# adaLN loads taken by TensorE in pairs, every second step

## What was changed

TensorE takes two adaLN loads behind each other where it took one: in the main loop the loads l and l + 1 in every step with an even number counted from step 18, between its two units (in step 18 itself behind the second unit), and none in the other steps; in the first stage two half loads behind every second unit in place of one behind each. The order and the conditions of the loads are as before.

```diff
         def supers_at(l):
 
-            first, last = l + ADA_LEAD * (l > L_LOOP), l + ADA_LEAD
-            return [A_SUPER + i - L_LOOP for i in range(first, last + 1) if i < L_LAST_ADA - LATE_ADA]
+            pair = range(l - L_LOOP, l - L_LOOP + 2) if (l - L_LOOP) % 2 == 0 else ()
+            return [A_SUPER + i for i in pair if i < L_LAST_ADA - LATE_ADA - L_LOOP]
...
                     if n == 8:
                         mod_block(b + 1)
-                    if n < 8:
+                    if n < 8 and n % 2:
+                        ada_block(b + 1, n - 1)
                         ada_block(b + 1, n)
...
                 unit(l, 0)
-                for a in supers_at(l)[:1]:
-                    ada_super(a)
+                if l > L_LOOP:
+                    for a in supers_at(l):
+                        ada_super(a)
...
                 unit(l, 1)
-                for a in supers_at(l)[1:]:
-                    ada_super(a)
+                if l == L_LOOP:
+                    for a in supers_at(l):
+                        ada_super(a)
```

## The computation

```python
def _adaln(cvec, w_ada, b_ada):                  # w_ada: 2048 x 12288
    mod = jax.nn.silu(cvec) @ w_ada + b_ada
    return jnp.split(mod, N_MOD, axis=-1)        # sh1, sc1, ga1, sh2, sc2, ga2
...
h = _modulate(xp, norm1_g[l], sh1c, sc1c)
u_f, q, k, v, g_a, g_b = _project(h, w_in[l], b_in[l])        # h @ w_in: 2048 x 8192
na = _ctx_self_attention(q, k, v)                             # latents: neighbourhood attention
xp = xp + ga1c * _merge(u_f, na, g_a, g_b, w_fourier[l], w_na_o[l], w_out[l])
h2 = _modulate(xp, norm2_g[l], sh2c, sc2c)
xp = xp + ga2c * _hier_moe(h2, ...)                           # 16 experts, top 2 of one group
```

## Where the time went without the edit

| | |
|---|---|
| median of 3 runs (range) | 1222.41 us (1220.7 to 1224.62) |
| span of the profiled execution | 1222.5 us |
| TensorE busy (share of the span) | 1140.5 us (93%) |
| VectorE, ScalarE busy | 538.3 us (44%), 370.7 us (30%) |
| chain that ended last | PE 73%, DMA 23% |
| TensorE busy, 60 to 150 us | 90 of 90 us |
| TensorE busy, 300 to 600 us | 300 of 300 us |
| DMA, 60 to 90 us | 386 GB/s |
| DMA, 300 to 400 us; 400 to 500 us | 274; 322 GB/s |
| DMA, 800 to 1222 us | 417 GB/s |

### Its profile

The page is one execution under the profiler, slowest core; times in us unless marked ns, Lnnn a source line. Parts: engine busy times, 40 slices in busy tenths (PEclk is TensorE's granted clock), DMA queues, the critical chain, the costliest instruction groups (busy, mean ns, idle before and its releaser), DMA issues.

```text
span 1222.5 us, 14507 instructions
## 1 busy us (share of the span) xinstructions
PE 1140.5 (93%) x5593; PEld 679.2 (56%) x5593; DVE 538.3 (44%) x784; ACT 370.7 (30%) x520; POOL 45.5 (4%) x83
## 2 busy tenths in 40 slices
PE   5799999999999999999999999999998888988795
PEld 2566666767776667677777865444343333423232
DVE  0364566554555444455456645034324142414046
ACT  3342343434433333333345534221112011201023
POOL 0210100110000220000000000000000000000000
PEclk9999999999999999999999999899999999999998
DMA  9999979877778998888875579899999999999998
GB/s 359 384 386 379 361 283 332 307 274 278 271 262 293 313 340 304 324 315 309 279 243 172 210 281 422 368 423 423 423 423 423 423 424 422 423 423 423 424 412 345
DMA packets 114404, 424.27 MB, mean 347 GB/s; under 512 B 8912, under 2 KB 9088, under 8 KB 81440
## 3 DMA queue, kind: packets, MB, share of 16 engines
q1 hardware_dynamic: 109600, 411.59, 87.7%
q0 software_dynamic: 4144, 11.16, 2.7%
q10 hardware_dynamic: 592, 0.59, 0.1%
HBM read 419.36 MB, written 3.95 MB: 346 GB/s over the span
## 4 chain that ended last, share of the span: by engine, by line
PE 73%; DMA 23%; SPq 1%; DVE 1%; issue 1%; ACT 0%; DVEq 0%
PE bank L765 15%; PE bank L767 14%; PE bank L766 14%; PE bank L1131 10%; DMA mraw<-in_w_exp_up 6%; PE bank L746 5%; DMA mraw<-in_w_exp_gate 3%; PE bank L1161 3%; PE bank L1072 2%; PE bank L730 2%; DMA mraw_g<-in_w_exp_down 2%; DMA mraw_y<-in_w_exp_gate 2%; DMA mraw_x<-in_w_exp_up 2%; DMA mraw_g<-in_w_exp_up 2%; DMA mraw_y<-in_w_exp_up 2%; DMA araw<-in_w_ada 2%
## 5 line engine op out<-in xcount | busy, mean ns | idle before, releaser
L1654 DVE TENSOR_TENSOR w_lo<-raw,w_hi 128x1024 fp32r<-128x1024 f32 x192 | 233.1, 1224 | 260.3 <-ACT w_hi L1302 259.5
L1302 ACT ACTIVATE w_hi<-raw 128x1024 fp32r<-128x1024 f32 x192 | 202.0, 1058 | 319.9 <-PE bank L767 234.7
L765 PE MATMUL bank<-w_hi,h_hi 128*128 128x512 f32 x512 | 209.6, 409 | 5.3 <-DVE h_lo L1688 2.6
L1131 PE MATMUL bank<-mraw,xg 128*64 128x512 f32 x768 | 193.9, 602 | 16.0 <-DMA mraw<-in_w_exp_gate 7.8
L767 PE MATMUL bank<-w_hi,h_lo 128*128 128x512 f32 x512 | 200.6, 392 | 0.0
L766 PE MATMUL bank<-w_lo,h_hi 128*128 128x512 f32 x512 | 200.3, 391 | 0.0
L765 PEld LDWEIGHTS bank<-w_hi,h_hi 128*128 128x128 f32 x512 | 96.5, 189 | 63.9 <-issue 38.8
L1131 PEld LDWEIGHTS bank<-mraw,xg 128*64 128x64 f32 x768 | 61.8, 138 | 119.0 <-issue 114.6
L767 PEld LDWEIGHTS bank<-w_hi,h_lo 128*128 128x128 f32 x512 | 96.5, 189 | 21.5
L766 PEld LDWEIGHTS bank<-w_lo,h_hi 128*128 128x128 f32 x512 | 96.7, 189 | 17.5
L1161 PE MATMUL bank<-mraw,hidT 128*64 128x512 f32 x320 | 83.3, 596 | 16.2 <-DMA mraw<-in_w_exp_down 13.8
(11 more groups left out here) (282 smaller groups left out, 1307.8 us busy)
## 6 DMA issues: line engine op xcount, KB each, us to landing
raw<-in_w_in SPq DMA_DIRECT2D x64, 1024.0 KB, 5.8
raw<-in_w_ada SPq DMA_DIRECT2D x64, 1024.0 KB, 7.2
mraw<-in_w_exp_up SPq DMA_DIRECT2D x51, 1024.0 KB, 20.8
mraw<-in_w_exp_gate SPq DMA_DIRECT2D x49, 1024.0 KB, 20.9
mraw<-in_w_exp_down SPq DMA_DIRECT2D x40, 1024.0 KB, 21.0
araw<-in_w_ada SPq DMA_DIRECT2D x64, 512.0 KB, 11.0
raw<-in_w_out SPq DMA_DIRECT2D x16, 1024.0 KB, 5.1
raw<-in_w_na_o SPq DMA_DIRECT2D x8, 1024.0 KB, 5.9
```

Of the source, the lines that this page charges most:

```text
L765: nc.tensor.matmul(o, hi[:, k, s], wh, start=k == first, stop=False)
L1131: last = nc.tensor.matmul(out[x * CAP:(x + 1) * CAP], xg[:, q * LOAD_K + kk, e * CAP:(e + 1) * CAP], slab(slot)[:, kk * COL:(kk + 1) * COL ...
L1302: nc.scalar.activation(w_hi[:, u % AHEAD], r, ACT.Copy).then_inc(hi_ready, 1)
L1654: v.tensor_tensor(w_lo[:, u % AHEAD], r, w_hi[:, u % AHEAD].bitcast(F32), ALU.subtract).then_inc(raw_done[n % RAW], 4)
```

## Forecast, written ahead of the run

The prediction took TensorE to bound the kernel up to about 730 us; 7.9 us from the main loop (19 x 0.34 + 10 x 0.14) plus 2.5 us from the first stage gave 10.4 us, so 1212 us, 8 times in 10 between 1208 and 1217.5.

## Measured

The edit saved 0.52% of the run time.

The kernel took 1216.95 us (median of 4 runs, 1215.86 to 1218.7) against 1223.2 us before (4 runs of the same session): 0.9948 of the time, 95% interval 0.9932 to 0.9964, or 6.25 us less. The forecast was 1212 us, 8 times in 10 between 1208 and 1217.5.

What follows compares the result with a forecast made beforehand.

Steps and rivals of the forecast that it cites:

- the entry into the adaLN matmuls: Main loop on TensorE: one load costs 1.20 us, a second behind it 0.86 us, so a pair saves 0.34 us.
- Attention and Fourier steps: Main loop: in 10 steps losing their load, attention or Fourier matmuls stand anyway, so the pair saves only about 0.14 us.
- First stage: First stage: 12 pairs save 4.1 us at most, counted as 2.5 us for flat DMA rate and later buffer release.
- a load now held back a step still has over a step until it is needed: Main loop: DMA moves 274 to 322 GB/s, so loads held back a step should still land in time; no loss counted.
- The end: Experts behind TensorE's part are DMA-bound and start when it is done, so savings ahead move the end by as much.
- The rival: Late releases starve the first stage's queue, main-loop load bursts delay weight splits: about 1228 us; chance of slower 0.02.

## Looking back

### Why the prediction was right, and where its terms were off

The direction, the main mechanism and the range were right; the size was overstated, with 10.4 us forecast and 6.25 us measured (0.9932 to 0.9964 of the time before). The forecast was 7.9 us from the main loop and 2.5 us from the first stage; the starts of the dense steps show 5.50 and 0.35 us. The measured time lies only 0.55 us inside the slow end of the range, and that is partly luck: the pairs in the attention and Fourier steps were put 10 x (0.32 - 0.14) = 1.8 us too low, which made up for part of what the waits took.

**The main cause of the gain is that TensorE pays the entry into the adaLN matmuls once for two loads.** The prediction put it at 0.34 us for a pair; the traces show 0.32 us for each pair over long stretches of the main loop. The proof is the run in which the main loop takes two loads in the same even steps but on either side of a unit: it took 1.0005 of the time before (0.9995 to 1.0015), and its last dense step starts 0.19 us earlier than before, where pairs in the main loop alone bring 5.45 us. TensorE waited on no adaLN load in that loop, so no new wait hid a gain.

**Attention and Fourier steps: the step that undersized the gain.** For 10 pairs the prediction counted 0.14 us in place of 0.34, since other fp32 matmuls stand there anyway. That was wrong: between steps 23 and 41, where they stand, a pair saved 0.32 us as elsewhere. With an adaLN load ahead of a Fourier group, from the last dense matmul ahead of them to the first behind them took 2.96 us (342.09 to 345.05 us, before); the same group without the load took 1.77 us (340.88 to 342.65 us, after). The load costs 1.19 us there, as it does alone (1.20 us). So the cost does not belong to fp32; it belongs to the adaLN matmuls on 32 columns. The Trainium skill, in TensorEngine Tiling (Array Packing), Key Properties, says that a change of the tiling mode, and not only of the tile, drains TensorE. The trace agrees in where the cost stands: ahead of a load the distance between starts grows from 0.227 to 0.31 us, and ahead of the Fourier group, which uses the whole array, it stays at 0.23 us. These 0.08 us are a quarter of the 0.34; the rest stands behind the load. That the tiling mode is the reason, and not something else about these matmuls, no run shows.

**First stage: a term of 2.5 us that measured 0.35.** Dense step 18, the first of the main loop, started only 0.35 us earlier, and 0.30 us earlier in the run that has no pairs in the first stage: the pairs brought next to nothing there. The prediction marked the term down from 4.1 us for the flat DMA rate and for adaLN buffers that come free later. The second is what counted, through the order of the queue: dense loads stand behind adaLN half loads, whose buffers a pair releases later. These dense loads land late, VectorE splits them late and empties a bank late, and TensorE waits five times, 2.8 us together. With the dense load issued ahead of the half loads, and nothing else changed, those five waits were gone, DMA moved 385 in place of 375 GB/s from 90 to 120 us, and step 18 started 3.15 us earlier than before the change.

**Main loop: "a load now held back a step still has over a step until it is needed".** This step failed at two places: the second load of a pair had not landed, TensorE was idle for 1.28 and 0.97 us, and the pair fell apart into two entries. From dense matmul to dense matmul these pairs took 3.66 and 3.35 us where others took 2.17, so they cost 1.49 and 1.18 us. A third wait, which no term of the prediction had, was for VectorE to empty a bank ahead of the first attention transposes (0.97 us idle; 198.19 to 199.54 us between starts, less the usual 0.23, is 1.12 us). With 29 pairs at 0.32 us the loop should have brought 9.3 us; less these 3.8 us that is 5.5, as measured. The first wait on a load comes from the loop's first pair, which stands behind a unit where the others stand between two: the buffers come free late, and four loads are issued within 1.9 us. With that pair moved between the units this wait was gone, a new one of 0.33 us came, and the last dense step started 0.7 us earlier. The wait at the transposes stayed; it is probably the time of an adaLN load that had covered the emptying, which no run isolates. The other wait on a load, at 501 us, had its load issued at 488.26 us as the third in a row, and recurs in every run with pairs (0.96 to 1.19 us idle); what holds it up was not tried.

**The end.** That what is saved ahead of the experts moves the end was right: the last dense step started 5.85 us earlier, and the time fell by 6.25 us. The stretch behind it took 508.0 us before and 506.5 us after. In the profiles of the other runs it lay between 506.0 and 508.2 us, so this difference needs no cause in the change.

**The rival**, a slower end of 1228 us by starvation in the first stage's queue and by bursts of loads in the main loop, was real in kind: it cost 2.8 us of idle time in the first stage and 2.7 us at the two late loads of the main loop, and not the 16 us that lie between 1212 and 1228 us.

### What to carry to other kernels

In this kernel small matmuls on 32 of TensorE's columns cost an entry each time they interrupt full ones. Where yours do, put several behind each other, and count the saving by the distances between starts (here 0.32 to 0.34 us for each entry saved), not by the durations of the records. Taking work in larger groups releases its buffers later, so look in an in-order load queue at what stands behind the loads that now wait: here moving the dense loads ahead of them gave back what the grouping had lost (dense step 18 started 3.15 us earlier than before, in place of 0.35). Also look at what the moved work had covered; an emptying of a bank that was just in time can turn into a wait (here probably 0.97 us).

### What was not expected of the hardware

- An adaLN load on 32 columns costs the same 1.19 to 1.20 us beside fp32 matmuls of full width as between float32r ones; dense matmuls pass into the Fourier group without a longer distance (0.23 us).
- A queue that looked saturated by the DMA share (1.02 to 1.05 in stretches of 30 us from 60 to 150 us, after the change) still had room in it: the order of its loads alone moved the end of the first stage by 2.8 us (173.66 to 170.86 us).
